# The scan of a state-space mixer: step sizes applied to x instead of to the scores, both directions masked in one product

### Which function is being tuned?

```
xdt    = x * dt[..., None]                     # step sizes of one direction
cum    = cumsum(dt * a)                        # within a chunk
decay  = exp(where(lower, cum[l] - cum[s], -inf))
scores = einsum('bclgn,bcsgn->bcgls', C, B)    # once per group
y_diag = einsum('bcgrls,bcsgrp->bclgrp', scores[:, :, :, None] * decay, xdt)
y_off  = einsum('bclgn,bcgrpn,bclgr->bclgrp', C, h_prev, exp(cum))
y      = y_diag + y_off                        # forward scan + reversed scan
```

### Which lines change?

- The step sizes are applied to x. ScalarE makes xdt, x times dt, for both directions of a chunk, one multiplication for each head and direction (32 of 128 x 64 for each chunk). The first chunk's are made ahead of the first exponential, those of a later chunk within the units of the chunk before.
- VectorE masks the scores for both directions in one instruction, and one product of 128 x 1024 makes M (both directions, four heads) from masked scores and exponentials. GA and GB are gone.
- TensorE multiplies each direction's M with that direction's xdt and sums the two in PSUM: 8 output matmuls for each unit instead of 4.
- The eight swishes (`finish_v`) run together after unit 8's exponential instead of one after each of eight units.
- xdt lies where blocks 2 and 3 of `w_out` were loaded, so these loads wait for the last output matmul of the scan.

```diff
-    (SUL, GB, GA, otmp), ssd_end = tmp(0, [
-        ("SUL", [P, 2, 2, P]), ("GB", [P, 2, 512]), ("GA", [P, 2, 512]), ("otmp", [P, D])])
+    (SUL, M, otmp), ssd_end = tmp(0, [
+        ("SUL", [P, 2, 2, P]), ("M", [P, 2, 2, 512]), ("otmp", [P, D])])
+    xdt = at("xdt", [P, 2, 2, D], W0 + 16384)
...
                 for m in range(len(pairs(main)) * KD):
+                    if m == 2:
+                        sp.wait_ge(*W("yd_ready", len(main) * G))
...
+                    if g == 0:
+                        pe.wait_ge(*W("xdt_ready", q // G + 1))
                     for r in range(R):
                         pr = g * 256 + (r // 2) * P
-                        m = pe.matmul(PS[:, 3, r * P:(r + 1) * P], GB[:, q % 2, r * P:(r + 1) * P],
-                                      xtok[:, ch, pr:pr + P], start=True, stop=True)
+                        for d in range(2):
+                            m = pe.matmul(PS[:, 3, r * P:(r + 1) * P], M[:, q % 2, d, r * P:(r + 1) * P],
+                                          xdt[:, (q // G) % 2, d, pr:pr + P], start=d == 0, stop=d == 1)
...
+                def scale_x(ci, parts):
+
+                    for d, h0, h1 in parts:
+                        for h in range(h0, h1):
+                            f = main[ci] * 32 + d * H + h
+                            ins = act.mul(xdt[:, ci % 2, d, h * HD:(h + 1) * HD], xtok[:, main[ci], h * HD:(h + 1) * HD],
+                                          dts[:, DTV, f:f + 1])
+                    return ins
+
+                scale_x(0, [(0, 0, H), (1, 0, H)]).then_inc(S("xdt_ready"), 1)
                 for q, (ch, g) in enumerate((ch, g) for ch in main for g in range(G)):
                     act.wait_ge(*W("arg_ready", q + 1))
                     if q >= 2:
                         act.wait_ge(*W("m_ready", q - 1))
                     act.activation(E[:, q % 2, :], PS[:, 0, :], ACT.Exp).then_inc(S("e_ready"), 1)
-
-                    act.wait_ge(*W("sul_ready", 2 * q + 2))
-                    for r in range(R):
-                        f = ch * 32 + H + g * R + r
-                        ins = act.mul(GA[:, q % 2, r * P:(r + 1) * P], SUL[:, q % 2, 1, :], dts[:, DTV, f:f + 1])
-                    ins.then_inc(S("ga_ready"), 1)
-                    if 1 <= q <= KD:
-                        finish_v(q - 1)
+                    ci = q // G + 1
+                    if g and ci < len(main):
+                        if g == 1 and ci >= 2:
+                            act.wait_ge(*W("yd_ready", G * (ci - 1)))
+                        ins = scale_x(ci, [[(0, 0, H)], [(1, 0, H // 2)], [(1, H // 2, H)]][g - 1])
+                        if g == G - 1:
+                            ins.then_inc(S("xdt_ready"), 1)
+                    if q == KD:
+                        for k in range(KD):
+                            finish_v(k)
...
-                    for b, mk in enumerate((LE, GE)):
-                        TT(SUL[:, q % 2, b, :], PS[:, 1 + q % 2, 0:P], masks[:, mk, :], ALU.mult).then_inc(
-                            S("sul_ready"), 1)
+                    TT(SUL[:, q % 2, :, :], PS[:, 1 + q % 2, 0:P].unsqueeze(1).to_broadcast([P, 2, P]), masks[:, LE:GE + 1, :],
+                       ALU.mult).then_inc(S("sul_ready"), 1)
...
-                    for r in range(R):
-                        f = ch * 32 + g * R + r
-                        ins = STT(GB[:, q % 2, r * P:(r + 1) * P], SUL[:, q % 2, 0, :], dts[:, DTV, f:f + 1],
-                                  GA[:, q % 2, r * P:(r + 1) * P], ALU.mult, ALU.add)
-                    chain(ins)
+                    dve.wait_ge(*W("sul_ready", q + 1))
                     dve.wait_ge(*W("e_ready", q + 1))
-                    TT(GB[:, q % 2, :], GB[:, q % 2, :], E[:, q % 2, :], ALU.mult).then_inc(S("m_ready"), 1)
+                    TT(M[:, q % 2, :, :].rearrange("p d (r n) -> p d r n", r=R),
+                       SUL[:, q % 2, :, :].unsqueeze(2).to_broadcast([P, 2, R, P]),
+                       E[:, q % 2, :].rearrange("p (r n) -> p r n", r=R).unsqueeze(1).to_broadcast([P, 2, R, P]),
+                       ALU.mult).then_inc(S("m_ready"), 1)
```

More of the change, by code:

```diff
@@ L499, in build @@
     count(XBC // P, "taps_done conv_done")
-    count(units, "ga_ready dam_ready arg_ready e_ready s_ready m_ready yd_ready yd_taken")
-    count(2 * units, "sul_ready")
+    count(NT, "xdt_ready")
+    count(units, "sul_ready dam_ready arg_ready e_ready s_ready m_ready yd_ready yd_taken")
     count(len(reads(range(NT))), "o_ready o_taken")
@@ L862, in scores @@
                     if q >= 2:
-                        pe.wait_ge(*W("sul_ready", 2 * q - 2))
+                        pe.wait_ge(*W("sul_ready", q - 1))
                     pe.matmul(PS[:, 1 + q % 2, 0:P], bct[:, g, c5(ch):c5(ch) + P], bct[:, G + g, c5(ch):c5(ch) + P],
@@ L1370, in take_yT @@
                     act.copy(yhi[:, main[n], 0:KD // 2, :], yT[:, main[n], 0:KD // 2, :]).then_inc(S("yT_ready"), 1)
-                for name, v in (("ga_ready", len(main) * G), ("yd_ready", len(main) * G), ("o_taken", len(reads(main))),
+                for name, v in (("xdt_ready", len(main)), ("yd_ready", len(main) * G), ("o_taken", len(reads(main))),
                                 ("h_ready", len(UPDATES)), ("xw_ready", len(UPDATES))):
@@ L1784, in mask_scores @@
                     if q >= 2:
-                        dve.wait_ge(*W("ga_ready", q - 1))
-                    for b, mk in enumerate((LE, GE)):
-                        TT(SUL[:, q % 2, b, :], PS[:, 1 + q % 2, 0:P], masks[:, mk, :], ALU.mult).then_inc(
-                            S("sul_ready"), 1)
+                        dve.wait_ge(*W("m_ready", q - 1))
+                    TT(SUL[:, q % 2, :, :], PS[:, 1 + q % 2, 0:P].unsqueeze(1).to_broadcast([P, 2, P]), masks[:, LE:GE + 1, :],
+                       ALU.mult).then_inc(S("sul_ready"), 1)
                 mask_scores(0)
@@ L1793, in _ @@
                         mask_scores(q + 1)
-                    dve.wait_ge(*W("ga_ready", q + 1))
                     if q >= 2:
                         dve.wait_ge(*W("yd_ready", q - 1))
-                    for r in range(R):
-                        f = ch * 32 + g * R + r
-                        ins = STT(GB[:, q % 2, r * P:(r + 1) * P], SUL[:, q % 2, 0, :], dts[:, DTV, f:f + 1],
-                                  GA[:, q % 2, r * P:(r + 1) * P], ALU.mult, ALU.add)
-                    chain(ins)
+                    dve.wait_ge(*W("sul_ready", q + 1))
                     dve.wait_ge(*W("e_ready", q + 1))
-                    TT(GB[:, q % 2, :], GB[:, q % 2, :], E[:, q % 2, :], ALU.mult).then_inc(S("m_ready"), 1)
+                    TT(M[:, q % 2, :, :].rearrange("p d (r n) -> p d r n", r=R),
+                       SUL[:, q % 2, :, :].unsqueeze(2).to_broadcast([P, 2, R, P]),
+                       E[:, q % 2, :].rearrange("p (r n) -> p r n", r=R).unsqueeze(1).to_broadcast([P, 2, R, P]),
+                       ALU.mult).then_inc(S("m_ready"), 1)
                     if q:
```

### Where does the old version spend its time?

The page is one execution under the profiler, slowest core; times in us unless marked ns, Lnnn a source line. Parts: engine busy times, 40 slices in busy tenths (PEclk is TensorE's granted clock), DMA queues, the critical chain, the costliest instruction groups (busy, mean ns, idle before and its releaser), DMA issues.

```text
span 3180.8 us, 36250 instructions
## 1 busy us (share of the span) xinstructions
PE 2623.9 (82%) x12859; PEld 1780.3 (56%) x12859; DVE 2094.6 (66%) x2572; ACT 1374.5 (43%) x1958; POOL 438.4 (14%) x478
## 2 busy tenths in 40 slices
PE   4999997687948999999996789987894877877773
PEld 3778784455736777777774668855572322222221
DVE  2999998876457999999995799989753211111112
ACT  5221335335646787787784522435342211121111
POOL 0220005421033010000001100024300000000001
PEclk8999998888968999999998799998996999999997
DMA  7764211015576999999997323110147999999996
GB/s 260 241 228 157 61 40 53 14 47 187 184 268 261 375 380 382 373 380 382 372 379 244 104 78 89 42 65 14 65 175 293 399 403 400 399 402 404 400 404 243
DMA packets 257916, 766.97 MB, mean 241 GB/s; under 512 B 19118, under 2 KB 107246, under 8 KB 257806
## 3 DMA queue, kind: packets, MB, share of 16 engines
q1 hardware_dynamic: 232231, 691.61, 57.3%
q0 software_dynamic: 18880, 68.30, 6.8%
q10 hardware_dynamic: 6695, 5.60, 0.5%
HBM read 727.66 MB, written 37.78 MB: 241 GB/s over the span
## 4 chain that ended last, share of the span: by engine, by line
PE 49%; DVE 24%; DMA 11%; SPq 9%; ACT 4%; issue 3%; POOL 0%; DVEq 0%; ACTq 0%; POOLq 0%
PE PS L987 23%; DVE cacc L1702 9%; SPq L656 7%; PE PS L752 6%; PE PS L946 6%; DMA wraw<-in_exp_w_gate 5%; DMA wraw<-in_exp_w_down 4%; PE PS L1034 3%; PE PS L772 2%; PE PS L681 2%; DVE acc L1654 2%; SPq L647 2%; DVE wlow L1670 2%; DVE GB L1799 1%; PE PS L930 1%
## 5 line engine op out<-in xcount | busy, mean ns | idle before, releaser
L1927 DVE TENSOR_TENSOR wlo<-wr,whi 128x1408 fp32r<-128x1408 f32 (+1 forms) x427 | 593.8, 1453 | 53.4 <-ACT whi L1437 53.3
L1437 ACT CAST whi<-wr 128x1408 fp32r<-128x1408 f32 (+1 forms) x432 | 508.0, 1241 | 44.6 <-PE PS L987 39.2
L1702 DVE SCALAR_TENSOR_TENSOR cacc<-vT,par,cacc 128x783 f32<-128x783 f32 (+1 forms) x464 | 429.1, 925 | 14.2
L1034 PE MATMUL PS<-wraw,selF 128*64 128x512 f32 (+1 forms) x1536 | 340.3, 585 | 103.5 <-DMA wraw<-in_exp_w_up 59.6
L752 PE MATMUL PS<-uhi,whigh 128*128 128x512 f32 (+1 forms) x896 | 319.6, 357 | 39.5 <-DVE wlow L1670 39.0
L752 PE MATMUL PS<-uhi,wlow 128*128 128x512 f32 (+1 forms) x896 | 314.6, 351 | 0.0
L752 PE MATMUL PS<-ulo,whigh 128*128 128x512 f32 (+1 forms) x896 | 314.0, 350 | 0.0
L1034 PEld LDWEIGHTS PS<-wraw,selF 128*64 128x64 f32 x1536 | 105.4, 141 | 329.9 <-issue 180.4
L2001 DVE TENSOR_TENSOR gB<-PS,gB 64x1408 f32<-64x1408 f32 x16 | 25.9, 1617 | 370.6 <-ACT gB L1508 370.6
L2245 POOL TENSOR_TENSOR eps<-masks 128x1 f32<-128x1 f32 x64 | 39.6, 619 | 1365.5 <-DVE idg L1921 982.9
L752 PEld LDWEIGHTS PS<-uhi,whigh 128*128 128x128 f32 x896 | 173.8, 194 | 78.5 <-issue 36.1
(11 more groups left out here) (298 smaller groups left out, 4656.9 us busy)
## 6 DMA issues: line engine op xcount, KB each, us to landing
wr<-in_exp_w_gate SPq DMA_DIRECT2D x128, 704.0 KB, 7.4
wr<-in_exp_w_up SPq DMA_DIRECT2D x128, 704.0 KB, 7.4
wr<-in_exp_w_down SPq DMA_DIRECT2D x176, 512.0 KB, 5.4
wraw<-in_exp_w_gate SPq DMA_DIRECT2D x64, 1408.0 KB, 22.9
wraw<-in_exp_w_up SPq DMA_DIRECT2D x64, 1408.0 KB, 24.6
wraw<-in_exp_w_down SPq DMA_DIRECT2D x80, 1024.0 KB, 20.9
aslot<-in_ada_w SPq DMA_DIRECT2D x44, 1024.0 KB, 8.3
whalf<-in_w_in SPq DMA_DIRECT2D x80, 512.0 KB, 3.9
```

Of the source, the lines that this page charges most:

```text
L1034: m = pe.matmul(dst(kk, b, w), x_[kk], wraw[:, slot + kk, f:f + w], start=first, stop=last[kk])
L1437: act.copy(whi[:, slot, 0:width], wr[:, slot, 0:width]).then_inc(S("hi_made"), 1)
L1702: chain(STT(a, vT[:, j, v0 + k + 1:v0 + k + 1 + vw], tap(k + 1), a, ALU.mult, ALU.add))
L1927: TT(wlo[:, slot, 0:width], wr[:, slot, 0:width], whi[:, slot, 0:width].bitcast(F32), ALU.subtract).then_inc(S("lo_made"), 1)
```

### How fast was the old version?

| what | value |
|---|---|
| time before, median of 3 runs | 3180.96 us (3179.98 to 3180.97) |
| profiled execution, its time | 3182.56 us |
| profiled execution, its span in the trace | 3180.8 us |
| mean granted TensorE clock | 0.926 of full |
| TensorE matmul busy | 2623.9 us (82%) |
| VectorE busy | 2094.6 us (66%) |
| ScalarE busy | 1374.5 us (43%) |
| GpSimd busy | 438.4 us (14%) |
| mean DMA rate | 241 GB/s |

### What did the forecast say?

In both scans VectorE, TensorE and ScalarE take turns, no engine alone filling the stretch. Terms: -24 (products) - 35 (swishes) + 10 (batch) + 10 (starts) + 26 (output matmuls) = -13 us, giving 3168 us, between 3138 and 3193.

### Faster or slower?

The kernel now needs 1.1% less time.

The changed kernel takes 3146.78 us (median of 4 runs, 3146.01 to 3148.3) beside 3180.97 us before: 34.2 us less, ratio 0.9894 with a 95% interval of 0.9879 to 0.991.

What follows compares the result with a forecast made beforehand.

Steps and rivals of the forecast that it cites:

- VectorE's products: Both layers' scans: one 1024-wide product replaces five; with dropped chain step and merged mask 0.6 us per unit, about 24 us gained.
- TensorE's second set of output matmuls: On the scans' chain about once in two units: twice the output matmuls cost 23 to 41 us more, taken as 26.
- a shorter price of the output matmuls: In the scans: four output matmuls take 1.13 instead of 2.05 us, seen more often with a busier TensorE.
- The swish and its table loads: Early units of both scans: chain runs through woven table loads, 20 us per layer; most of 40 us returns, 35 counted.
- the batch: Both scans: eight swishes run together hold up one exponential, costing an estimated 5 us per layer, 10 us in the sum.
- The starts: Before each scan's first exponential: 32 multiplications, some 8 us, partly behind the reciprocal; 5 us per layer, 10 us in all.
- The later loads of `w_out`: After the scans: two output-weight loads move to the last product's end; some 20 us pass before TensorE's need, so no cost.

### Why was the prediction right in its direction and wrong in its size?

3168 us was forecast, with 3138 to 3193 around it; 3146.8 was measured. The direction held; the gain was 34 us where 13 were forecast.

**VectorE's products: 24 us forecast, and this is the main cause of the outcome.** With VectorE's old instructions put back (four products of 128 x 128 and one of 128 x 512 for each unit) and ScalarE and TensorE left with the changed kernel's work, the kernel took 3189.66 us, 42.9 us more than the changed kernel (some 40 by the ratios to the kernel before, 1.0021 and 0.9894): the whole gain and more. Of the 3.3 us that this added to a turn of two units, some 1.1 came by way of TensorE's clock. The term was too small because two readings failed. The new 1024-wide product was priced at 2.24 us, a mean of ten sums into Y of which one took 10.97 us; the median of that line was 1.225 us, and the new product's is 1.22. And the old products were priced by their mean, 4 x 0.464 us, where the chain in the middle of the scan ran through those units in which the four took 2.70 us. They took that long while GpSimd made the masks of dt * a, and 1.13 us when it was idle. With a quarter of that mask work the old kernel took 3140.91 us, so GpSimd's masks cost it up to 41.5 us, not all of it by these products (the run also relieved the stalled sum into Y). One long product comes through beside the same masks in 1.35 us, and GpSimd's four masks take 6.98 instead of 5.11 us, off the chain but for 6.3 us of GpSimd's work in the second scan.

**TensorE's second set of output matmuls: 26 us of cost forecast, none measured.** With each output matmul issued twice, the kernel before took 3177.04 us, 3.4 us less than unchanged. With half of them left out, the changed kernel took 3147.97 us, no less than with all. The forecast allowed for a shorter price of the output matmuls, but not of the matmuls behind: at the full clock the state read takes 1.74 us, and it took 2.36 to 3.43 us before, which pays for the extra outputs. The granted clock between 600 and 660 us went from 0.80 to 1.00. Only the balance is free: with half of them left out, outputs and read took 13.6 instead of 15.4 us in the three turns ahead of 604 us, and 4.5 instead of 3.8 us in the steady ones. This step was wrong in kind: the cost was charged by the instruction, at a clock that moved with the instruction (doubled in the kernel before, it rose from 0.80 to 0.89; halved in the changed one, it fell from 1.00 to 0.89).

**The swish and its table loads: 35 us of gain less 10 for the batch forecast, 4 to 9 measured.** Gathering the eight swishes alone gave the old kernel 4.2 us, and weaving them in again cost the changed kernel 8.9 us. The step that failed is the path: the forecast had the chain of the early units run through the woven table loads. In the trace of the kernel before it ran through three of the 32 (at 533.02, 546.68 and 2165.21 us, 3.8 us together); elsewhere in the early units it ran mostly through VectorE's and TensorE's work. Even loads on the chain do not all come back: woven into the changed kernel, 18 of them (23 us) stood on it, and gathering them gave 8.9 us.

**The starts: 10 us of cost forecast, 14 seen.** The 32 multiplications ahead of the first exponential took 7.62 us in each layer, and in both of the changed kernel's scans they stand on the chain. Counted from the last square root ahead of the scan, the first unit's finished product came 6.0 us later in the first scan and 8.2 us in the second. The reciprocal that was to hide them hid little. The forecast's 8 us for the multiplications was near, but not by its working: 32 at 0.39 us are 12.5 us. Each was recorded at 0.335 us, and they started 0.238 us apart.

**The later loads of `w_out`: nothing forecast, nothing seen.** In the second layer the first four blocks follow one another after the scan with only the short transposes between them (starting at 2242.03, 2250.04, 2257.78 and 2265.53 us).

The misses went both ways: 26 us too much cost for TensorE and some 19 us too little gain for VectorE on one side, 16 to 21 us too much gain for the swish and 4 us too little cost for the starts on the other. That the direction came out right was in part luck: with the swish at its measured 4 to 9 us and the rest as forecast, the sum would have come out 3 to 8 us slower. The effects are not independent (the extra matmuls made the turn 0.15 us shorter with the old products and 0.8 us shorter with the new one), so they are not to be added to the microsecond.

### What carries over to other kernels?

- Price an instruction by its median and its shortest time, and look at the longest before using a mean. Then read what it takes in those units through which the chain runs, and which engine is at work beside it.
- Where VectorE and GpSimd work side by side on SBUF, one long VectorE instruction can be worth much more than its element count says against several short ones; see whether the engine that then waits is off the chain.
- Count which instructions of a kind stand on the chain of waits before pricing what their removal gives back; here three of 32 table loads did.
- Extra matmuls on a TensorE that pauses for several microseconds in each turn can be free: count the price of the matmuls behind them, too.

### What did the runs show of the hardware that was not expected?

- Four VectorE products of 128 x 128 took 2.70 us beside GpSimd's masks and 1.13 us alone; one product of 128 x 1024 took 1.35 and 1.22 us. GpSimd's mean mask went from 1.21 to 1.52 us in exchange.
- A VectorE sum can lose far more than one GpSimd instruction's time. In the kernel before, from the timeline:

```profile
571.04 10.97 DVE L1768 TENSOR_TENSOR Y<-Y,otmp 128x1024 f32<-128x1024 f32 x1
571.05 4.06 POOL L2174 TENSOR_TENSOR dAm<-masks,dts 128x512 f32<-128x512 f32 x4
...
575.04 1.92 POOL L2188 TENSOR_TENSOR xw<-xtok,dts 128x1024 f32<-128x1024 f32 x1
576.90 4.02 POOL L2174 TENSOR_TENSOR dAm<-masks,dts 128x512 f32<-128x512 f32 x4
```

  The sum began 0.01 us before GpSimd's first mask, took 1.22 us elsewhere, and ended after nine GpSimd instructions had gone by. What made GpSimd keep its turn for all nine, and not for one, was not tried.
- Twice the output matmuls made the kernel before 0.13% faster (interval 0.04 to 0.23%).
